# Last steps of a dense feed-forward block in another order, and the next layer's first product begun on half of x

## What was changed

The blocks of the dense part are listed in `DENSE_ORDER`. The last step's up product stands ahead of the down product of the step before; the two down products follow each other. `hidT` has two buffers, used in turn, so that the last step's hidden values are turned while the down product before runs (after its piece 1). The last down product does all of columns 0 to 511, then all of 512 to 1023, with a signal after each; VectorE adds each half to `x` on its own. Layer 1 turns the first half of `x`, does piece 0 of its first product, and turns the second half after that.

```diff
+DENSE_ORDER = [("gate", 0), ("up", 0)]
+for _i in range(1, DENSE_STEPS - 1):
+    DENSE_ORDER += [("gate", _i), ("down", _i - 1), ("up", _i)]
+DENSE_ORDER += [("gate", DENSE_STEPS - 1), ("up", DENSE_STEPS - 1), ("down", DENSE_STEPS - 2), ("down", DENSE_STEPS - 1)]
...
-        hidT = [f[:, 0:4, :].rearrange("p (t c) s -> p t (c s)", t=TT) for f in (Bhi, Blo)]
+        hidT = [[f[:, 4 * r:4 * r + 4, :].rearrange("p (t c) s -> p t (c s)", t=TT) for f in (Bhi, Blo)] for r in range(2)]
...  TensorE, start of a layer
-                for j in range(4):
-                    if l == 1 and j % 2 == 0:
-                        pe.wait_ge(L["y_done"], TT * (j // 2 + 1))
-                    if l == 0 and j % 2 == 0:
-                        pe.wait_ge(x_in[j // 2], 16)
-                    turn("mix_t", x, j)
-                rows_out(0, H, turn_name="mix_t")
+                def turn_x(half):
+                    if l == 0:
+                        pe.wait_ge(x_in[half], 16)
+                    else:
+                        pe.wait_ge(L["y_done"], TT * (half + 1))
+                    turn("mix_t", x, 2 * half)
+                    turn("mix_t", x, 2 * half + 1)
+
+                turn_x(0)
+                if l == 0:
+                    turn_x(1)
+                rows_out(0, H, turn_name="mix_t", after=lambda p: turn_x(1) if l == 1 and p == 0 else None)
...  TensorE, last down product
+                def ff_last(f, n, w):
+                    pe.wait_ge(L["hidT_ready"], past("hidT_ready") + n + 1)
+                    chunks = (w + P - 1) // P
+                    for c in range(2):
+                        for p in range(chunks):
+                            pe.wait_ge(lo_done, past("lo_done") + PIECES * (MIX_BLOCKS + f) + p + 1)
+                            wt = weights(MIX_BLOCKS + f, p, "down")
+                            m = min(P, w - p * P)
+                            for a in range(TT):
+                                ins = product(bank[Y[a][c]][:, :], both(wt, slice(0, m), 0, slice(c * 512, (c + 1) * 512)),
+                                              both(hidT[n % 2], slice(0, m), a, slice(p * P, (p + 1) * P)),
+                                              start=False, stop=(p == chunks - 1))
+                            if p == chunks - 1:
+                                ins.then_inc(L["y_ps"], 1)
+                            elif c == 1:
+                                ins.then_inc(pe_piece, 1)
...  TensorE, order of the last steps
-                        ff_down(3 * i, TT, HB, i - 1, first=(i == 1), last=False)
-                        ff_columns(3 * i + 1, H, UP, TT, w_of(i), L["up_ps"])
-                    i = DENSE_STEPS
-                    pe.wait_ge(L["silu_done"], past("silu_done") + i)
+                        if i < DENSE_STEPS - 1:
+                            ff_down(3 * i, i - 1)
+                            ff_columns(3 * i + 1, H, UP, TT, w_of(i), L["up_ps"])
+                    i = DENSE_STEPS - 1
+                    pe.wait_ge(L["hidT_ready"], past("hidT_ready") + i)
+                    ff_columns(3 * i, H, UP, TT, DENSE_TAIL, L["up_ps"])
+                    pe.wait_ge(L["silu_done"], past("silu_done") + i + 1)
                     turn_vectors(1)
-                    ff_turn(TT, DENSE_TAIL, i - 1)
-                    ff_down(3 * i - 1, TT, DENSE_TAIL, i - 1, first=False, last=True)
+                    ff_down(3 * i + 1, i - 1, after=at_piece(1, lambda: ff_turn(TT, DENSE_TAIL, i)))
+                    ff_last(3 * i + 2, i, DENSE_TAIL)
...  ScalarE, start of layer 1
-                    act.wait_ge(L["up_ps"], past("up_ps"))
+                    act.wait_ge(L["y_ps"], past("y_ps") - 2)
                     first_split(0)
                     small_split()
                     act.wait_ge(pe_piece, past("pe_piece"))
                     first_split(1)
                     act.wait_ge(L["vec_sb"], 3)
+                    turn_hi("mix_t", Hhi, "norm_mix", (0, 1))
                     sums(0, 0)
-                    turn_hi("mix_t", Hhi, "norm_mix")
+                    act.wait_ge(L["y_ps"], past("y_ps"))
                     first_split(2)
+                    turn_hi("mix_t", Hhi, "norm_mix", (2, 3))
                     sums(0, 1)
...  VectorE, start of layer 1
+                    first_split(0)
+                    small_split()
+                    add_last(0)
+                    first_split(1)
+                    turn_lo("mix_t", H, "norm_mix", (0,))
+                    add_last(1)
+                    turn_lo("mix_t", H, "norm_mix", (1,))
+                    first_split(2)
+                    turn_lo("mix_t", H, "norm_mix", (2, 3))
...  ScalarE and VectorE, dense block, after the split at piece 1 of the next to last down product
+                            if (what, i, p) == ("down", DENSE_STEPS - 2, 1):
+                                vectors(3)
+                                ff_hidT(TT, DENSE_TAIL, i + 1)
```

More of the change, by code:

```diff
@@ L183 @@
     "vec_ps": 3, "vec_sb": 3, "x_exp": 8, "x_negmax": 4, "x_o": 4, "x_o_hi": 4, "x_o_sb": 4, "x_prob": 4,
-    "x_pt": 4, "x_pt_sb": 4, "x_score": 4, "y_ps": 6,
+    "x_pt": 4, "x_pt_sb": 4, "x_score": 4, "y_ps": 7,
 }
@@ L387, in kind_of @@
                 return "columns" if is_columns(k) else "rows"
-            f = k - MIX_BLOCKS
-            return "down" if f >= 2 and (f % 3 == 0 or f == DENSE_BLOCKS - 1) else "rows"
+            return "down" if DENSE_ORDER[k - MIX_BLOCKS][0] == "down" else "rows"
         pe_piece = sem("pe_piece")
@@ L473, in ahead, with step_of @@
             return s // PIECES, s % PIECES
[L475 to L481, removed]
+        def step_of(f):
+            return DENSE_ORDER[f]
         def wait_piece(eng, f, p):
-            what, i = step_of(f, DENSE_STEPS)
+            what, i = step_of(f)
             if p < dense_pieces(f) - 1:
@@ L606, in dense_load @@
                                     .then_inc(slot, 16)
[L608 to L614, removed]
+                    for f, (what, i) in enumerate(DENSE_ORDER):
+                        dense_load(f, what, i)
                     for n in range(RAW):
@@ L1103, in ff_turn, with ff_down @@
                     ins.then_inc(L["hid_tr"], 1)
-                def ff_down(f, tiles, w, n, first, last):
+                def ff_down(f, n, after=None):
+                    pe.wait_ge(L["hidT_ready"], past("hidT_ready") + n + 1)
+                    for p in range(PIECES):
+                        pe.wait_ge(lo_done, past("lo_done") + PIECES * (MIX_BLOCKS + f) + p + 1)
+                        wt = weights(MIX_BLOCKS + f, p, "down")
+                        for a in range(TT):
+                            for c in range(2):
+                                ins = product(bank[Y[a][c]][:, :], both(wt, ALL, 0, slice(c * 512, (c + 1) * 512)),
+                                              both(hidT[n % 2], ALL, a, slice(p * P, (p + 1) * P)),
+                                              start=(n == 0 and p == 0), stop=False)
+                        ins.then_inc(pe_piece if p < PIECES - 1 else L["y_ps"], 1)
+                        if after is not None:
+                            after(p)
@@ L1107, in ff_down @@
+                def ff_last(f, n, w):
                     pe.wait_ge(L["hidT_ready"], past("hidT_ready") + n + 1)
                     chunks = (w + P - 1) // P
[L1109 to L1114, removed]
-                                ins = product(bank[Y[a][c]][:, :], both(wt, slice(0, m), 0, slice(c * 512, (c + 1) * 512)),
-                                              both(hidT, slice(0, m), a, slice(p * P, (p + 1) * P)),
-                                              start=(first and p == 0), stop=(last and p == chunks - 1))
-                        ins.then_inc(pe_piece if p < chunks - 1 else L["y_ps"], 1)
+                    for c in range(2):
+                        for p in range(chunks):
+                            pe.wait_ge(lo_done, past("lo_done") + PIECES * (MIX_BLOCKS + f) + p + 1)
+                            wt = weights(MIX_BLOCKS + f, p, "down")
+                            m = min(P, w - p * P)
+                            for a in range(TT):
+                                ins = product(bank[Y[a][c]][:, :], both(wt, slice(0, m), 0, slice(c * 512, (c + 1) * 512)),
+                                              both(hidT[n % 2], slice(0, m), a, slice(p * P, (p + 1) * P)),
[4 more added lines that the diff above has]
+                                ins.then_inc(pe_piece, 1)
@@ L1672, in ff_silu, with ff_hidT @@
                     ins.then_inc(L["silu_done"], 1)
-                def ff_hidT(tiles, w, n, half=0):
+                def ff_hidT(tiles, w, n):
                     act.wait_ge(L["hid_tr"], past("hid_tr") + n + 1)
@@ L1678, in ff_hidT @@
                     for a in range(tiles):
-                        ins = act.activation(hidT[0][:, a + half, 0:whole], bank[UP[a]][:, 0:whole], ACT.Copy)
```

(26 more changed lines are left out.)

## The program it belongs to

```python
def swiglu(h, w13, w2):
    gate, up = jnp.split(h @ w13, 2, axis=-1)
    return (jax.nn.silu(gate) * up) @ w2

def reference(...):
    for l in range(DEPTH):                                  # 2 layers
        h = rms_norm(x, norm_mix[l])
        x = x + hybrid_mixer(h, w_in[l], ...)               # h @ w_in first
        x = x + cross_attention(rms_norm(x, norm_xattn[l]), ...)
        h = rms_norm(x, norm_ffn[l])
        if l % 2 == 0:
            x = x + swiglu(h, ffn_w13[l // 2], ffn_w2[l // 2])   # hidden width 2752
        else:
            x = x + moe_swiglu(h, ...)
    return rms_norm(x, norm_final)
```

## Where the time went without the edit

| what | value |
|---|---|
| median of 3 runs (lowest, highest) | 1999.08 us (1997.63, 1999.78) |
| the profiled execution's own time / its span | 1999.44 us / 1997.7 us |
| busy share of the span: PE, DVE, ACT | 98%, 75%, 64% |
| chain that ended last: PE, DVE, ACT, issue | 89%, 5%, 3%, 2% |
| mean granted TensorE clock | 0.994 of full speed |
| landing of a 1024 KB load of `ffn_w`, median | 5.0 us |
| last gate and last up product (192 columns), TensorE | 560.14 to 566.81, with 1.1 us of turning in it, and 578.06 to 583.33 us |
| next to last down product, TensorE | 566.81 to 578.06 us |
| last down product, TensorE | 587.76 to 596.1 us |

### One profiled run, no edit

The page is one execution under the profiler, slowest core; times in us unless marked ns, Lnnn a source line. Parts: engine busy times, 40 slices in busy tenths (PEclk is TensorE's granted clock), DMA queues, the critical chain, the costliest instruction groups (busy, mean ns, idle before and its releaser), DMA issues.

```text
span 1997.7 us, 25076 instructions
## 1 busy us (share of the span) xinstructions
PE 1965.9 (98%) x9672; PEld 1640.8 (82%) x9672; DVE 1496.1 (75%) x1399; ACT 1281.9 (64%) x1232; POOL 37.8 (2%) x72
## 2 busy tenths in 40 slices
PE   8999999999989999999999999999999999999998
PEld 7978889888879888889788888888888888888886
DVE  5875675455446956674488998888989898898987
ACT  5557556454435567465577777777777777777776
POOL 2100000000000000000100000000000000000000
PEclk9999999999999999999999999999999999999999
DMA  7444555455555444555399999999999999999996
GB/s 236 154 166 143 188 177 167 145 173 189 175 160 160 160 161 152 186 169 180 147 378 375 360 366 360 360 378 357 362 368 354 380 351 369 368 350 382 348 372 237
DMA packets 197406, 527.61 MB, mean 264 GB/s; under 512 B 6080, under 2 KB 41112, under 8 KB 197288
## 3 DMA queue, kind: packets, MB, share of 16 engines
q1 hardware_dynamic: 194848, 520.12, 72.8%
q0 software_dynamic: 2000, 5.06, 0.8%
q10 hardware_dynamic: 440, 0.83, 0.1%
HBM read 523.88 MB, written 2.10 MB: 263 GB/s over the span
## 4 chain that ended last, share of the span: by engine, by line
PE 89%; DVE 5%; ACT 3%; issue 2%; DMA 0%; SPq 0%; DVEq 0%; ACTq 0%
PE psum L807 28%; PE psum L809 27%; PE psum L808 27%; DVE sb_wlo L1843 2%; ACT sb_whi L1376 1%; PE psum L1217 1%; PE psum L801 1%; PE psum L1044 1%; PE psum L1022 1%; DVE sb_qk L1966 1%; DMA sb_raw<-in_w_in_dram 0%; PE psum L1185 0%; PE psum L1199 0%; PE psum L1187 0%; PE psum L925 0%
## 5 line engine op out<-in xcount | busy, mean ns | idle before, releaser
L2311 DVE TENSOR_TENSOR sb_mlo<-sb_mraw,sb_mhi 128x2048 fp32r<-128x2048 f32 x337 | 770.0, 2291 | 103.3 <-ACT sb_mhi L1652 96.9
L1652 ACT ACTIVATE sb_mhi<-sb_mraw 128x2048 fp32r<-128x2048 f32 x337 | 645.9, 1919 | 263.6 <-PE psum L809 263.6
L1843 DVE TENSOR_TENSOR sb_wlo<-sb_raw,sb_whi 128x1024 fp32r<-128x1024 f32 (+1 forms) x310 | 374.0, 1209 | 344.0 <-ACT sb_whi L1376 340.8
L1376 ACT ACTIVATE sb_whi<-sb_raw 128x1024 fp32r<-128x1024 f32 (+1 forms) x310 | 322.7, 1046 | 339.7 <-PE psum L809 305.6
L807 PE MATMUL psum<-sb_mhi,sb_Bhi 128*128 128x512 f32 x896 | 358.4, 400 | 1.0 <-DVE sb_Blo L2336 0.9
L809 PE MATMUL psum<-sb_mhi,sb_Blo 128*128 128x512 f32 x896 | 353.5, 394 | 0.0
L808 PE MATMUL psum<-sb_mlo,sb_Bhi 128*128 128x512 f32 x896 | 353.3, 394 | 0.0
L807 PE MATMUL psum<-sb_whi,sb_Hhi 128*128 128x512 f32 (+1 forms) x704 | 279.3, 397 | 4.4 <-DVE sb_wlo L1843 3.3
L809 PE MATMUL psum<-sb_whi,sb_Hlo 128*128 128x512 f32 (+1 forms) x704 | 272.1, 386 | 0.0
L808 PE MATMUL psum<-sb_wlo,sb_Hhi 128*128 128x512 f32 (+1 forms) x704 | 271.9, 386 | 0.0
L807 PEld LDWEIGHTS psum<-sb_mhi,sb_Bhi 128*128 128x128 f32 x896 | 168.7, 188 | 42.4 <-DVE sb_mlo L2311 4.6
(11 more groups left out here) (328 smaller groups left out, 2291.0 us busy)
## 6 DMA issues: line engine op xcount, KB each, us to landing
sb_mraw<-in_moe_w_dram SPq DMA_DIRECT2D x170, 2048.0 KB, 8.7
sb_raw<-in_w_in_dram SPq DMA_DIRECT2D x63, 1024.0 KB, 5.1
sb_raw<-in_ffn_w_dram SPq DMA_DIRECT2D x30, 1024.0 KB, 5.0
sb_raw<-in_x_wkv_dram SPq DMA_DIRECT2D x16, 1024.0 KB, 5.3
sb_raw<-in_gla_proj_dram SPq DMA_DIRECT2D x8, 1024.0 KB, 5.0
sb_raw<-in_m_proj_dram SPq DMA_DIRECT2D x8, 1024.0 KB, 5.0
sb_raw<-in_w_out_dram SPq DMA_DIRECT2D x8, 1024.0 KB, 5.0
sb_raw<-in_x_wq_dram SPq DMA_DIRECT2D x8, 1024.0 KB, 5.1
```

Of the source, the lines that this page charges most:

```text
L1376: act.activation(split_piece(whi, k, p, kind, w)[0:rows], raw_piece(k, p, kind, w)[0:rows], ACT.Copy)\
L1652: act.activation(ring(n)[0], raw_part(n), ACT.Copy).then_inc(L["m_hi"], 1)
L1843: dve.tensor_tensor(split_piece(wlo, k, p, kind, w)[0:rows], raw_piece(k, p, kind, w)[0:rows], split_piece(whi, k, p, kind, w)[0:rows].bit ...
L2311: dve.tensor_tensor(lo, raw_part(n), hi.bitcast(F32), ALU.subtract).then_inc(L["m_lo"], 1)
```

## Timing with the edit

The kernel needs nearly the same time, 0.27% less.

The kernel with the change takes 1993.80 us (median of 11 runs, 1992.46 to 1994.67); before takes 1998.40 us (11 runs, 1997.63 to 2000.01). The ratio is 0.9973, with a 95% interval of 0.9966 to 0.9981: 5.4 us faster by the ratio (3.8 to 6.8), 4.6 us by the medians. The forecast was 1992.7 us, range 1990.5 to 1995.2.

The account below looks back on a forecast made before the run. TensorE was taken to bound the kernel. Gains of 6.1 us (last dense step) and 0.6 us (start of layer 1), less 0.3 us of small costs, made 6.4 us: 1992.7 us, range 1990.5 to 1995.2.

Parts of the forecast that it names:

- Idle time and slow clock of the last step: Last up, turn, down chain: 3.5 us of TensorE idle time and 2.6 us of slow clock, both gained, 6.1 us.
- Splits of the down weights under the short pieces of the last up product: Wide splits of the down weights fall under the last up product's 1.3 us pieces: up to 0.5 us lost.
- The strongest way against the change, late loads of the down weights: Down weights land late, TensorE waits about 2.5 us, clock falls for 2.6 us: only 1.3 us gained, 1997.8 us.
- The start of layer 1: From last down product to layer 1's first product, turning half of x first: 3.9 instead of 4.5 us, 0.6 gained.
- ScalarE and VectorE have room for the rest before the later pieces need it: At the start of layer 1, both engines finish the remaining work before later pieces need it; no size of its own.
- nothing behind takes the gain back: After the changed stretches, the 6.4 us gain stays whole, since TensorE bounds the rest of the kernel too.

## Afterwards

### Why the prediction was right in its main term and wrong in a small one

What made the kernel faster is the new order of the last dense steps. Before, gating, turning and splitting of the last step's hidden values stood between its up and its down product, and TensorE waited 1.64 and 1.83 us for them; the clock fell to 0.50 and twelve matmuls took 5.36 us. With the order gate, up, down, down, all this runs under the down product of the step before. With the order changed alone the kernel took 1992.89 us beside 1999.96 us of before (ratio 0.9969, interval 0.9957 to 0.9981), which is as much as the full change gives (0.9973, 0.9966 to 0.9981).

- **Idle time and slow clock of the last step, forecast as a gain of 6.1 us: right.** The trace shows 6.02 us less from the last gate product to the end of the last down product. The share of the clock was tested by filling the two pauses of the kernel before with matmuls into an unused bank: the product then started at the same time, the clock stayed at 1.00, the stretch was 2.4 us shorter, and the kernel took 1997.26 us beside 1999.96. With the order changed alone the stretch was 29.71 us instead of 36.03, 6.3 us less: 2.4 us of clock, forecast as 2.6, and about 3.9 us of pauses (6.3 less 2.4), forecast as 3.5. Counted by starts of matmuls the pauses are longer than their 1.64 and 1.83 us of recorded idle time, since the records of matmuls reach beyond the start of the next. In the wake of the pauses, matmuls of 512 columns start 0.43 us apart in the kernel before (588.35 to 588.78), against 0.23 us at the upper level. The Trainium skill, page "TensorE: Matmul & The Clock Gate", section "Wait — 56ns, not 53.3ns?", gives a distance of 426.7 ns between the starts of back-to-back matmuls of 512 columns at 1.2 GHz. By that rule, the trace agrees, with its 0.43 us.
- **Splits of the down weights under the short pieces of the last up product, forecast as a loss of 0.3 us: not there.** The last up product took 5.36 us (567.04 to 572.40) and 5.34 us before. Going by column halves costs about as much instead: from the last gate product to the end of the last down product it is 29.71 us with the order changed alone and 30.01 with the halves, and at each of the three switches between pieces the next matmul starts 0.1 us later than in a run of equal ones (585.30 to 585.62, for instance).
- **The strongest way against the change, late loads of the down weights: did not happen.** TensorE waits for nothing between the start of the last up product (567.0 us) and the end of the last down product.
- **The start of layer 1, forecast as a gain of 0.6 us: wrong, a loss of 0.44 us** (15.97 us instead of 15.53 from the end of the last down product to the `cols` matmuls, which spread the inverse norm scales). The first product does start 2.8 us after the last down product, as forecast, instead of 4.5. The step that failed is "ScalarE and VectorE have room for the rest before the later pieces need it". From the start of the first product to the `cols` matmuls it was 11.07 us and is 13.15. In it are 0.8 us of turning, forecast as 1.1, and then two waits that were not in the forecast: 0.38 us ahead of piece 3 (602.40, where piece 2 is through, to 602.78) for its split, and 0.75 us ahead of the `cols` matmuls (605.60 to 606.35) for the inverse scales. Both are counted from 0.23 us after the start of the matmul before (602.17 and 605.37). The same 15.97 us from the last down product to the `cols` matmuls were measured when this start and the column halves were put into the kernel with the old order.
- **That nothing behind takes the gain back: not quite so in the trace.** The kernel after is 0.23 us later at the last gate product already (560.37 instead of 560.14) and loses about 0.55 us more between the `cols` matmuls and the end. No run isolated either.

The ScalarE timeline of the kernel after shows why the split and the inverse scales come late. The second half of `x` is turned only after piece 0, so ScalarE (ACT) ends its high parts (`sb_Hhi`) at 598.71; its sum of squares comes after that, then the split of piece 3 (`sb_whi`, 600.25), and then a table load and the root (`sb_rstd`).

```profile
596.71 2.00 ACT L1391 ACTIVATE sb_Hhi<-psum,sb_vcol 128x256 fp32r<-128x256 f32 x4 [0.98 <-PE psum L795]
...
600.25 1.06 ACT L1396 ACTIVATE sb_whi<-sb_raw 128x1024 fp32r<-128x1024 f32 x1
601.33 1.28 ACT L1381 ACT_TABLE_LOAD   x1
602.95 0.20 ACT L1381 ACTIVATE sb_rstd<-sb_ssum 128x2 f32<-128x2 f32 x1 [0.34 <-DVE sb_ssum L1835]
```

The same rows of the kernel before, in which ScalarE goes on without the 0.98 us of idle time:

```profile
598.49 4.02 ACT L1371 ACTIVATE sb_Hhi<-psum,sb_vcol 128x256 fp32r<-128x256 f32 x8
...
606.08 1.28 ACT L1361 ACT_TABLE_LOAD   x1
607.63 0.20 ACT L1361 ACTIVATE sb_rstd<-sb_ssum 128x2 f32<-128x2 f32 x1 [0.26 <-DVE sb_ssum L1813]
```

Counted from the end of the last down product, the root comes 12.57 us later after the change (602.95 less 590.38) and came 11.46 us later before (607.63 less 596.17). The table load is in both, with 1.28 us. The Trainium skill, page "ScalarE: Activation LUTs", section "What ACT_TABLE_LOAD costs", has about 1283 ns for the load. By that figure, the trace agrees. Putting back the start of layer 1 alone (all of `x` turned before the first product), while the last down product still went by column halves, gave 1991.80 us beside 1998.91 (ratio 0.9963, interval 0.9949 to 0.9977): the product began 3.3 us after the last down product and ran without a wait, and the `cols` matmuls came 14.37 us after it, instead of 15.97 with the change and 15.53 before. In these traces, then, the column halves are worth keeping and the start on half of `x` takes back more than they give. The measured times alone do not show it, as the intervals overlap.

By the trace the sum of the two stretches is 6.02 less 0.44, 5.58 us, against a forecast of 6.4, and 4.8 us are left in the whole spans, by the 0.23 and 0.55 us just named. The medians give 4.6 us and the ratio 5.4 us, within 3.8 to 6.8. The forecast time of 1992.7 us was met within its range although the start of layer 1 went the other way, as that term was small beside the order's.

### What to carry to other kernels

Where a loop is pipelined over steps (the down product of one step under the work of the next), look at its last step: the chain that the steady state hides stands bare there, and swapping two products can hide it once more, for one buffer more. Count a pause of TensorE with what its clock does afterwards, and count the later pauses too, as a fall avoided at one place may come at the next. Before beginning a product on half of its input, follow the second half's way through the other engines, the norm's sum and root included; here it became the last to arrive.

### What the runs showed of the hardware that was not expected

- In these traces a fall of the clock depends on more than the pause just before it. A pause of 1.73 us at the start of layer 1 left the clock at 1.00 in the full change. With the last turning put behind the whole of the next to last down product, there was a pause of 1.83 us some 9 us ahead of the same pause of 1.73 us; the clock then fell to 0.50, and the next 12 matmuls took 4.40 us instead of 2.87. A pause of 1.50 us ahead of the turning of `x` left the clock up in the kernel before, where it had just risen; it fell there once the dense block had no pause (order changed alone: 0.56 between 592 and 594 us) or once its pauses were filled with matmuls (0.50 between 596 and 598 us).
- How long the lower level lasts differs too. Before, it ended at 593.1 us, in the last down product by pieces (12 matmuls of 128 rows, then 12 of 64). With the same product by column halves (6 of 128 rows, 6 of 64, and again) after the same pauses, it was still 0.50 at 596 us. No run tells whether the order of the rows or the moment is the reason.
- What the clock costs moves from trace to trace in parts that no edit touches. In the router of layer 1 the way from the second group of `sb_gqk` matmuls to the first product of the experts holds a stretch at the lower level in every trace. It took 13.04 us before and 13.03 us with the full change, but 11.66 us with the order changed alone and 11.40 us with all of `x` turned first. So single traces are compared here by the stretch that was changed and not by their whole spans.
